# A hybrid decoder block on eight cores: GLA states and S5 far phases reordered, attention's output sums moved behind the query rows, second norm split over two engines

## What was changed

GLA's second chunk state is computed ahead of the shared S5 tables; the first head's output is computed between the scans of the second pair's gates; the chunk totals are summed by doubling; the far S5 phases come behind the second transpose of keys; one adaLN reduction goes behind the evacuation of the third S5 input tile. In attention, the sums over a head's squared output, and ScalarE's root of them, stand behind the next head's query rows. Thirteen gate tiles, not twelve, are copied raw and put through the sigmoid together, and the last head's steps come one tile later. In the second norm VectorE computes the halo of all eight tiles at once and the odd tiles, ScalarE the even ones. The last down step finishes one output half before the other.

```diff
-RAW_GATES = 12
+RAW_GATES = 13
-GATE_HALO, GATE_WT, GATE_HWT, GATE_PV, GATE_OSUM = 1, 4, 5, 8, 11
+GATE_HALO, GATE_WT, GATE_HWT, GATE_PV, GATE_OSUM = 2, 5, 6, 9, 12
...
@@ TensorE
-                    if ready is not None:
+                    if ready == "h2":
+                        pe.wait_ge(s(("h2_even", "h2_odd")[k % 2]), k // 2 + 1)
+                    elif ready is not None:
                         pe.wait_ge(s(ready), k // per + 1)
...
             if h:
-                mid |= {5: lambda: values(h - 1), 7: lambda: out_sums(h - 1)}
+                mid |= {5: lambda: values(h - 1)}
             window(("dv", h), mid=mid)
             if h < DH - 1:
                 rows(("dq", h + 1), h_q)
+                if h:
+                    out_sums(h - 1)
                 turned_values(h)
...
             if n == 0:
+                out_sums(DH - 2)
                 turned_values(DH - 1)
+            if n == 1:
                 scores(DH - 1)
...
+            if k < NF - 1:
...
+            else:
+                for m0, m1 in OUT_PARTS:
+                    part = slice(m0 * P, m1 * P)
+                    for n, (x, w) in enumerate(((act_hi, hi), (act_hi, lo), (act_lo, hi))):
+                        ins = mm(pX[:, part], x[:, k, :], w[:, part], start=False, stop=(n == 2))
+                    ins.then_inc(s("down_summed"), 1)
@@ ScalarE
             if h:
                 out_squares(h - 1)
-                out_rstd(h - 1)
             src = full(act, ("dv", h))
             act_(d_vT[:], src[:], ACT.Copy).then_inc(free(("dv", h)), 1)
             if h < DH - 1:
                 queries(h + 1)
+                if h:
+                    out_rstd(h - 1)
                 values(h)
...
-        for k in range(KD):
+        act.wait_ge(s("halo2_ready"), 1)
+        for k in range(0, KD, 2):
             act.wait_ge(s("t2_ready"), k + 1)
-            act_(h2[:, k, :], sq2[:, k, :], ACT.Identity, scale=scale2[:, k:k + 1], bias=mod[:, M_SH2 + k:M_SH2 + k + 1]
-                 ).then_inc(s("h2_lin"), 1)
+            act_(h2[:, k, HALO:NQ], sq2[:, k, HALO:NQ], ACT.Identity, scale=scale2[:, k:k + 1],
+                 bias=mod[:, M_SH2 + k:M_SH2 + k + 1]).then_inc(s("h2_even"), 1)
...
-        act.wait_ge(s("down_used"), NF)
-        for hf in range(2):
-            half = slice(hf * HALF, (hf + 1) * HALF)
-            act_(down_tok[:, half], pX[:, half], ACT.Copy).then_inc(s("tok_copied"), 1)
+        for n, (m0, m1) in enumerate(OUT_PARTS):
+            part = slice(m0 * P, m1 * P)
+            act.wait_ge(s("down_summed"), n + 1)
+            act_(down_tok[:, part], pX[:, part], ACT.Copy).then_inc(s("tok_copied"), 1)
@@ VectorE
-        def s5_shared():
+        def s5_powers():
             for n in (1, 2, 4):
                 cmul(...)                      # powers of lambda
             low_weights(("gk", 1))
+        def s5_shared():
             dve.wait_ge(s("BC_in"), 16)
...
+        def s5_far_phases():
             d(v.tensor_copy(s_hi[0][:, :, 1], s_lo[0][:, :, LC - 1]))
             one(v.tensor_copy(s_hi[1][:, :, 1], s_lo[1][:, :, LC - 1]))
...
-        def gate_sums(i):
+        def gate_sums(i, between=None):
             for n in range(NCH):
                 t0 = n * CHUNK
                 d(v.tensor_tensor_scan(g_S[:, t0:t0 + CHUNK], ones[:, 0:CHUNK], g_z[:, t0:t0 + CHUNK], 0.0, MUL, ADD))
+            if between:
+                between()
             w()
-            for n in range(PRE - 2, -1, -1):
-                one(TT(g_tot[:, n:n + 1], g_tot[:, n:n + 1], g_tot[:, n + 1:n + 2], ADD))
+            for n in (1, 2, 4, 8):
+                if n < PRE:
+                    one(TT(g_tot[:, 0:PRE - n], g_tot[:, 0:PRE - n], g_tot[:, n:PRE], ADD))
...
-        s5_shared()
+        s5_powers()
         gates_z(1)
         chunk_states(0)
+        s5_shared()
         inner(0)
         low_weights(("gv", 2))
         in_tables(0)
-        gate_sums(1)
-        gla_out(0)
+        gate_sums(1, between=lambda: gla_out(0))
...
         s5_phases()
         keys_T(1)
         queries(1)
+        s5_far_phases()
         phases(0)
...
         states(0)
-        for _ in range(2):
-            ada_more()
+        ada_more()
         low_weights(("u", 3))
         u_evac(2)
+        ada_more()
         chunk_states(1)
...
-        for k in range(KD):
-            dve.wait_ge(s("sq2_ready"), k + 1)
-            TT(sq2[:, k, :], x_q[:, k, :], r2[:], MUL).then_inc(s("t2_ready"), 1)
-        for k in range(KD):
-            dve.wait_ge(s("h2_lin"), k + 1)
-            TT(h2[:, k, 0:HALO], h2[:, k, 0:HALO], cols[:, V["hvalid"]:V["hvalid"] + HALO], MUL).then_inc(s("h2_ready"), 1)
+        halo8, halo = [P, KD, HALO], h2[:, :, 0:HALO]
+        def normed(k):
+            TT(sq2[:, k, HALO:NQ], x_q[:, k, HALO:NQ], r2[:, HALO:NQ], MUL).then_inc(s("t2_ready"), 1)
+        d(TT(halo, x_q[:, :, 0:HALO], r2[:, 0:HALO].unsqueeze(1).to_broadcast(halo8), MUL))
+        normed(0)
+        w()
+        one(TT(halo, halo, scale2[:].unsqueeze(2).to_broadcast(halo8), MUL))
+        normed(1)
+        one(TT(halo, halo, mod[:, M_SH2:M_SH2 + KD].unsqueeze(2).to_broadcast(halo8), ADD))
+        TT(halo, halo, cols[:, V["hvalid"]:V["hvalid"] + HALO].unsqueeze(1).to_broadcast(halo8), MUL
+           ).then_inc(s("halo2_ready"), 1)
+        for k in range(1, KD, 2):
+            dve.wait_ge(s("t2_ready"), k + 1)
+            TS(h2[:, k, HALO:NQ], sq2[:, k, HALO:NQ], scale2[:, k:k + 1], mod[:, M_SH2 + k:M_SH2 + k + 1], MUL, ADD
+               ).then_inc(s("h2_odd"), 1)
+            if k < KD - 1:
+                normed(k + 1)
+                normed(k + 2)
```

More of the change, by code:

```diff
@@ L99 @@
 SQ, ADDED = 6, 4
+OUT_PARTS = ((0, 4), (4, 8))
 WARM = 20
@@ L576, in _ @@
             load_down(k)
-        for hf in range(2):
[L578 to L581, removed]
+        for m0, m1 in OUT_PARTS:
+            sp.wait_ge(s("out_ready"), m1)
+            sp.dma_start(a["out"][m0:m1].rearrange("m p t -> p m t"), out_sb[:, m0:m1]).then_inc(s("out_stored"), 16)
+        sp.wait_ge(s("out_stored"), 16 * len(OUT_PARTS))
     @block.gpsimd
@@ L1022, in _ @@
             for ag in range(2):
-                rows(("up", c, ag), h2, ready="h2_ready" if c == 0 and ag == 0 else None)
+                rows(("up", c, ag), h2, ready="h2" if c == 0 and ag == 0 else None)
         for k in range(NF):
@@ L1028, in _ @@
             hi, lo = down_hi[:, k % DOWN_HI], down_lo[:, k % DOWN]
-            for n, (x, w) in enumerate(((act_hi, hi), (act_hi, lo), (act_lo, hi))):
-                for hf in range(2):
-                    half = slice(hf * HALF, (hf + 1) * HALF)
[L1032 to L1036, removed]
+            if k < NF - 1:
+                for n, (x, w) in enumerate(((act_hi, hi), (act_hi, lo), (act_lo, hi))):
+                    for hf in range(2):
+                        half = slice(hf * HALF, (hf + 1) * HALF)
+                        ins = mm(pX[:, half], x[:, k, :], w[:, half], start=(k == 0 and n == 0), stop=False)
+                ins.then_inc(s("down_used"), 1)
+            else:
+                for m0, m1 in OUT_PARTS:
+                    part = slice(m0 * P, m1 * P)
+                    for n, (x, w) in enumerate(((act_hi, hi), (act_hi, lo), (act_lo, hi))):
+                        ins = mm(pX[:, part], x[:, k, :], w[:, part], start=False, stop=(n == 2))
+                    ins.then_inc(s("down_summed"), 1)
+        for n, (m0, m1) in enumerate(OUT_PARTS):
+            pe.wait_ge(s("tok_copied"), n + 1)
+            for m in range(m0, m1):
                 ins = tr(pY[:, m * P:(m + 1) * P], down_tok[:, m * P:(m + 1) * P], ident[:])
@@ L1287, in _ @@
             if n == 0:
+                out_rstd(DH - 2)
                 values(DH - 1)
+            if n == 1:
                 probabilities(DH - 1)
@@ L1921, in _ @@
                    ).then_inc(s("sq2_added"), 1)
+        dve.wait_ge(s("sq2_ready"), KD)
         dve.wait_ge(s("r2_ready"), 1)
-        for k in range(KD):
-            dve.wait_ge(s("sq2_ready"), k + 1)
-            TT(sq2[:, k, :], x_q[:, k, :], r2[:], MUL).then_inc(s("t2_ready"), 1)
-        for k in range(KD):
-            dve.wait_ge(s("h2_lin"), k + 1)
-            TT(h2[:, k, 0:HALO], h2[:, k, 0:HALO], cols[:, V["hvalid"]:V["hvalid"] + HALO], MUL).then_inc(s("h2_ready"), 1)
+        halo8, halo = [P, KD, HALO], h2[:, :, 0:HALO]
[16 more added lines that the diff above has]
+                normed(k + 2)
         def down_rest(k):
@@ L1949, in _ @@
             down_rest(k)
-        for hf in range(2):
-            dve.wait_ge(s("out_turned"), hf + 1)
-            for m in range(KD // 2 * hf, KD // 2 * (hf + 1)):
+        for n, (m0, m1) in enumerate(OUT_PARTS):
+            dve.wait_ge(s("out_turned"), n + 1)
+            for m in range(m0, m1):
                 STT(out_sb[:, m, :], pY[:, m * P:(m + 1) * P], mod[:, M_GT2 + m:M_GT2 + m + 1], x_q[:, m, HALO:NQ], MUL, ADD
```

## The computation

```python
h = rms_norm(x, norm1_g[l]) * (1.0 + sc1) + sh1
proj = h @ w_in[l]
gq, gk, gv, gr, glr, su, dq, dk, dv, gates = jnp.split(proj, split_pts, axis=-1)
o_a = gla_mixer(gq, gk, gv, gr, glr, ...)     # chunks of 64, cumulative log decay, chunk states
o_b = s5_mixer(su, ...)                       # complex diagonal recurrence, GELU, GLU
o_c = diff_attention(dq, dk, dv, ...)         # per head: softmax 0 - lam * softmax 1, then rms_norm
g_a, g_b, g_c = jnp.split(jax.nn.sigmoid(gates), 3, axis=-1)
merged = (g_a * (o_a @ w_branch_gla[l]) + g_b * (o_b @ w_branch_s5[l]) + g_c * (o_c @ w_branch_diff[l]))
x = x + gt1 * (merged @ w_out[l])
h = rms_norm(x, norm2_g[l]) * (1.0 + sc2) + sh2
x = x + gt2 * conv_gated_mlp(h, ffn_w_up[l], ffn_conv_w[l], ffn_conv_b[l], ffn_w_down[l])
```

## Baseline

| what | value |
|---|---|
| time, median of 2 runs | 599.43 us (598.44 to 600.42) |
| the profiled execution | 602.56 us, span of its slowest core 600.8 us |
| spans of the eight cores | 593.8 to 600.8 us |
| granted TensorE clock by core | 0.965 to 0.975 |
| TensorE busy | 557.1 us (93%) |
| VectorE busy | 395.2 us (66%) |
| ScalarE busy | 204.6 us (34%) |
| GpSimd busy | 47.6 us (8%) |
| chain of waits by engine | PE 58%, DVE 22%, DMA 10%, ACT 5%, SP queue 2% |
| HBM | 107.44 MB read, 184 GB/s over the span |

### One profiled run, no edit

How to read it: one execution, slowest core, us unless ns; L and a number is a source line. 1 busy time by engine, 2 the same in 40 slices (tenths; PEclk the granted TensorE clock), 3 DMA queues, 4 the chain that set the end, 5 groups by cost and what they waited for, 6 DMA issues and landing times.

```text
span 600.8 us, 9217 instructions; the slowest of 8 cores (593.8 to 600.8 us)
## 1 busy us (share of the span) xinstructions
PE 557.1 (93%) x3554; PEld 470.3 (78%) x3554; DVE 395.2 (66%) x939; ACT 204.6 (34%) x334; POOL 47.6 (8%) x78
## 2 busy tenths in 40 slices
PE   7779999899996999998998998999989899999996
PEld 5357888678785877776776676799989899999885
DVE  6789857889774847679688396484233244555683
ACT  4545542412220112424433324423121253333661
POOL 1210000200011000000000000000000001222300
PEclk9989999889997999899998899998999989999999
DMA  8996145611367254254640545769999969999891
GB/s 223 294 323 208 71 140 184 132 35 38 73 161 205 63 118 145 76 107 109 158 136 13 175 107 178 254 193 279 242 294 323 321 198 302 325 328 307 285 304 39
DMA packets 45166, 112.13 MB, mean 187 GB/s; under 512 B 12225, under 2 KB 19521, under 8 KB 44738
## 3 DMA queue, kind: packets, MB, share of 16 engines
q1 hardware_dynamic: 39074, 93.21, 51.0%
q10 hardware_dynamic: 6048, 18.33, 11.0%
HBM read 107.44 MB, written 2.90 MB: 184 GB/s over the span
## 4 chain that ended last, share of the span: by engine, by line
PE 58%; DVE 22%; DMA 10%; ACT 5%; SPq 2%; issue 2%; DVEq 0%; ACTq 0%
PE pB L681 13%; PE pA L681 11%; PE pA L635 9%; PE pB L635 5%; PE pX L1032 5%; DMA ada_place<-in_ada 4%; DMA ada_ring<-in_ada 3%; DMA w_ring<-in_w_branch 2%; DVE ada_place L1474 2%; PE pY L970 2%; DVE s_V L1644 1%; DVE ada_ring L1474 1%; PE pB L765 1%; PE pA L695 1%; PE pY L635 1%
## 5 line engine op out<-in xcount | busy, mean ns | idle before, releaser
L635 PE MATMUL pA<-h_hi,w_hi 128*128 128x512 f32 x176 | 60.4, 425 | 4.7 <-DVE u_tile L1584 4.7
L635 PE MATMUL pA<-h_hi,w_lo 128*128 128x512 f32 x176 | 55.9, 399 | 0.0
L635 PE MATMUL pA<-h_lo,w_hi 128*128 128x512 f32 x176 | 55.4, 397 | 0.0
L1474 DVE CUSTOM_DVE_ANT_0 ada_ring<-ada_ring,c_bc 128x1024 f32<-128x1024 f32 x32 | 38.7, 1246 | 24.6 <-DMA ada_ring<-in_ada 24.3
L681 PE MATMUL pB<-h,w_ring 128*128 128x130 f32 x352 | 45.0, 282 | 2.8 <-DVE h L1929 2.7
L681 PEld LDWEIGHTS pB<-h,w_ring 128*128 128x128 f32 x352 | 42.6, 197 | 3.7 <-issue 2.9
L610 POOL CAST w_hi<-w_ring 128x1024 fp32r<-128x1024 f32 x18 | 21.7, 1203 | 269.1 <-DMA w_ring<-in_w_in 269.1
L681 PE MATMUL pA<-h,w_ring 128*128 128x130 f32 x352 | 43.0, 274 | 0.0
L635 PEld LDWEIGHTS pA<-h_hi,w_hi 128*128 128x128 f32 x176 | 31.6, 193 | 14.0 <-DVE u_tile L1584 5.0
L681 PEld LDWEIGHTS pA<-h,w_ring 128*128 128x128 f32 x352 | 41.1, 190 | 0.0
L635 PEld LDWEIGHTS pA<-h_hi,w_lo 128*128 128x128 f32 x176 | 33.9, 193 | 7.6
(11 more groups left out here) (421 smaller groups left out, 1070.4 us busy)
## 6 DMA issues: line engine op xcount, KB each, us to landing
w_ring<-in_w_in SPq DMA_DIRECT2D x52, 512.0 KB, 6.0
w_ring<-in_w_up SPq DMA_DIRECT2D x44, 512.0 KB, 6.5
ada_ring<-in_ada ACTq DMA_DIRECT2D x15, 1024.0 KB, 7.5
down_raw<-in_w_down SPq DMA_DIRECT2D x22, 512.0 KB, 7.5
ada_place<-in_ada SPq DMA_DIRECT2D x7, 1024.0 KB, 25.3
w_ring<-in_w_branch SPq DMA_DIRECT2D x12, 512.0 KB, 12.3
w_ring<-in_w_out SPq DMA_DIRECT2D x8, 512.0 KB, 9.1
xT<-in_x SPq DMA_DIRECT2D x3, 1024.0 KB, 11.1
```

The source lines that it names most:

```text
L635: ins = mm(dst[:, hf * HALF:(hf + 1) * HALF], w[:, k, :], h[:, k, hf * HALF:(hf + 1) * HALF], start=start, stop=stop)
L1474: return v.tensor_tensor_reduce(out=tile, in0=tile, in1=c_bc[:], scale=1.0, scalar=0.0, op0=MUL, op1=ADD, accum_out=mod_raw[:, n:n + 1])
```

## Timing with the edit

The kernel now needs 2.5% less time.

The changed kernel takes 585.2 us (583.05 to 587.61, 11 runs) against 600.4 us before: the ratio is 0.9748 (0.9725 to 0.9772), 15.1 us less.

The account below looks back on a forecast made before the run. The prediction took TensorE to bound the kernel, so that only removed waits count. Its terms summed to 11.6 us, less some 2.5 us taken back, for a likeliest time of 590.4 us, from 587.0 to 596.5.

Parts of the forecast that it names:

- TensorE bounds the kernel, and the change can give no more than the waits that it takes away: Whole kernel: TensorE works down a fixed list, idle only where another engine is late; four waits carry nearly all the gain.
- The output sums: Attention, sums over a head's squared output: three waits, 5.2 us, go; ScalarE's root costs about 0.3 us a head; net 4.3.
- The last head's later scores and the thirteenth raw gate: At the gates: a sigmoid stall goes, a few tenths of a us, within 0.9 us shared with a copy at the end.
- The third S5 evacuation: S5 input: 4.7 us wait behind VectorE's adaLN transfer shrinks; the evacuation's own 1.15 us stay exposed; net 3.5 us.
- The chunk states: First chunk states no longer wait 2.6 us behind the shared S5 tables; 2.3 us kept, as VectorE leads the stretch behind.
- The second norm: Second norm's 2.7 us wait: two multiplies and three halo steps now precede the first tile, VectorE paces eight; net 0.6 us.
- The end: Kernel's end: one copy of 0.61 us goes off the path; 0.9 us together with the gates' sigmoid stall.
- 2.5 us given back to late weights or new waits: Deduction of some 2.5 us: late up tiles may wait for weights, DMA engines 98% busy; VectorE may be late elsewhere.

## Review

### Why the prediction had the right side and too small a gain

The main cause of the 15.1 us (ratio 0.9748, 0.9725 to 0.9772): TensorE, which works down a fixed list and sets the end, waits less for VectorE and ScalarE, and runs less time at its lower clock, to which it had fallen behind some of those waits. In the two profiles, per core, idle fell from 38.8 to 26.3 us and the time lost to the clock from 18.4 to 12.4 us. Over the timed runs the mean core went from 593.7 to 578.9 us (timed at different occasions) and lost 18.0 us to the clock before, 13.3 after: 4.7 of 14.8 us, about a third, are clock. The two halves were tried alone: the attention part (output sums behind the query rows, last head one gate tile later) gave 6.8 us (ratio 0.9886, 0.9847 to 0.9925), the GLA and S5 part 6.3 us (0.9895, 0.9865 to 0.9925). Their sum of 13.1 leaves 2.0 us for the second norm, the end and whatever arises only together; that remainder is within the intervals.

- **TensorE bounds the kernel, and the change can give no more than the waits that it takes away.** The first half held. The second is the step that failed: a wait costs its own length and, in GLA and S5, often a stretch at the lower clock too. On core 5 the granted clock stood at 0.54 and 0.57 in the 6 us behind waits of 2.6 and 4.7 us, and at 1.00 in the same work after the change. With the GLA and S5 part alone the mean clock rose from 0.9697 to 0.9771, up to 4.6 us per core of the 6.6 that the mean core gained. With the waits kept and filled with useless products it rose too, to 0.9742, though the 8.8 us of added products made the kernel 2.7 us slower. In attention the step held: with that part alone the mean clock stayed (0.9685 against 0.9697).
- **The output sums: 5.2 us of waits, 4.3 net.** The size came out. The attention part alone gave 6.8 us and the later last head alone 2.6, which leaves 4.2 us for the output sums. Their waits were 4.6 us in the mean of the eight cores; 5.2 is the slowest core's. ScalarE's root, charged 0.3 us a head, stalled nothing that can be seen in the scores.
- **The last head's later scores and the thirteenth raw gate: a few tenths.** Mis-sized. The kernel before with this alone took 2.6 us less (ratio 0.9957, 0.9936 to 0.9977). The forecast looked at the stall of 0.2 us at the gates' sigmoid and not at the two waits of 1.2 and 0.8 us at the last head, for the copied values and the halo maximum, which the inserted gate tiles fill.
- **The third S5 evacuation: 3.5 us net of a 4.7 us wait.** That the reduction made the wait is right: with the reduction put back into the changed kernel, the wait came back on all eight cores, 0.3 to 2.7 us. The size was read from the slowest core. On the others the wait was 0 to 4.6 us, 2.4 in the mean of all eight. The stage that holds it got 3.9 us shorter per core all the same: idle fell by 2.2 us and lost clock by 2.4, which overlap.
- **The chunk states: 2.6 us of wait, 2.3 kept.** Idle in that stage fell by 3.1 us per core, as other cores had also waited up to 2.5 us for the first head's square, and lost clock fell by 2.1 us. VectorE did not take it back.
- **The second norm: 0.6 us.** Too much. The wait ahead of the first up tile was 2.7 us and is 2.6: four small halo steps follow one another, and the first tile waits for all of them. The stages around it are 0.1 and 0.2 us shorter.
- **The end: part of 0.9 us.** The last stage is 0.5 us shorter. One output half is finished, copied and turned while the other still computes.
- **2.5 us given back to late weights or new waits.** Most of it did not come. The DMA engines were 98% busy at 320 GB/s in the late up tiles before, but TensorE hardly waited there, before or after: idle 0.1 us in the whole stage. Only the wait for branch weights grew, with idle in that stage up by 0.8 us per core, and the stage still got 0.3 us shorter, as 1.3 us less was lost to the clock.

The forecast gain was 9.1 us, from 599.4 us before, and 15.1 came. By size, it had left out or deducted: the clock, 4.7 us; the last head, 2.3; and the deduction of 2.5, of which 0.8 came. That is more than the missing 6.0 us, since other terms were too large: the S5 evacuation was read from the slowest core, and the second norm gave next to nothing. So it is in part luck that the forecast was no further off. What stays open is how much each single wait's clock is worth in time: the changed kernel with the reduction put back and the same with the wait filled differ too little (590.24 and 589.08 us). The second norm and the end were not tried alone.

### What to carry to other kernels

Where TensorE is the bound, price a wait twice: its own length, and the granted clock of the stretch around it against the same work elsewhere in the trace. Check, on cores where the wait is short or missing, that the clock is not low there anyway. Read a wait on all cores before it enters a sum, since the slowest core's largest wait can be twice the mean. And where one engine works down a fixed list, look for any independent tile that can stand between a producer on another engine and its consumer: one gate tile at the right place was worth 2.6 us, and no instruction had to get faster for it.

### What the runs showed of the hardware that was not expected

The length of a wait did not decide whether the clock fell behind it. At the first chunk states of the kernel before, core 1 waited 1.6 us and its clock was then 0.72 over 6 us; core 4 waited 2.6 us and its clock stayed at 1.00:

```profile
114.80:120.80 6.00, 6.00 (x23) 4.83 (x23) 5.78 (x8) 1.37 (x2) 2.06 (x1) 0.72 0.00 0
...
116.00:122.00 6.00, 5.89 (x30) 4.92 (x31) 5.16 (x9) 2.44 (x3) 0.00 (x0) 1.00 0.00 0
```

The clock also fell where TensorE had no wait at all. In the changed kernel it did so on five of eight cores around the second GLA state sums, behind S5 outputs of 17 and 34 columns. Core 0 there:

```profile
171.00:177.00 6.00, 6.00 (x43) 5.50 (x42) 1.88 (x3) 0.00 (x0) 0.00 (x0) 1.00 0.64 190
177.00:180.00 3.00, 3.00 (x26) 2.93 (x27) 2.18 (x3) 0.28 (x1) 0.65 (x1) 0.50 0.44 171
```

It did so in attention too. On core 5 after the change, between 304 and 322 us, nothing is listed that TensorE waited for, and its busy time is full. It worked on S5 outputs of 17 and 34 columns, then on scores that use half of the rows:

```profile
304.00:310.00 6.00, 6.00 (x46) 5.58 (x44) 5.93 (x8) 5.34 (x11) 0.00 (x0) 1.00 0.43 147
310.00:316.00 6.00, 6.00 (x32) 4.53 (x33) 0.84 (x2) 0.68 (x2) 0.00 (x0) 0.67 0.42 120
316.00:322.00 6.00, 6.00 (x19) 3.25 (x16) 2.68 (x6) 2.38 (x4) 0.00 (x0) 0.77 0.22 28
```

The stage that holds attention lost 3.6 to 6.0 us to the clock per core in all eight kernels profiled, with its waits or without, and 3.8 us after the change. Some of that lies at such places, which no removal of waits reached here.
